# The first eight modulation units in four column strips of TensorE, with the fold in the turn

## The edit

`silu_c` is laid into a wider tile, `silu_w`, of 32 columns a chunk, of which 30 are zero. Chunk `k` is multiplied in the strip of 32 columns of the array that begins at 32 (k mod 4), and its result goes to the 32 PSUM partitions of the same number; so each unit leaves four partial sums, of two chunks each, on partitions 0, 32, 64 and 96 (and the next one each, for the context). `mod_rows` keeps all 128 partitions. The turn becomes a product of each 128 x 128 block of `mod_rows` with `fold`, 128 x 2, which has ones where the four partial sums of a group lie, so that it turns and adds them at once.

```diff
-        mod_rows = sb("mod_rows", [2, NMOD1 * UW], stack=x_in_stack)
+        mod_rows = sb("mod_rows", [P, NMOD1 * UW], stack=x_in_stack)
+        silu_w = sb("silu_w", [P, KC, COLS], stack=x_in_stack)
+        fold = sb("fold", [P, 2], stack=x_in_stack)
...
             dve.memset(ones[:, :], 1.0).then_inc(ones_ready, 1)
+            dve.memset(silu_w[:, :, :], 0.0).then_inc(silu_wide, 1)
...
+            dve.wait_ge(silu_ready, 1)
+            dve.wait_ge(silu_wide, 1)
+            dve.tensor_copy(silu_w[:, :, 0:2], silu_c[:, :, :]).then_inc(silu_wide, 1)
+            dve.wait_ge(ident_loaded, 16)
+            dve.tensor_reduce(fold[:, :], ident[:, :].rearrange("p (j c) -> p c j", c=COLS)[:, 0:2, :], AX.X, ALU.add)\
+               .then_inc(fold_ready, 1)
...
-                dve.tensor_copy(mod_rows[:, u * UW:(u + 2) * UW], ps[0:2, u // 2, :]).then_inc(mod_rows_ready, 1)
+                dve.tensor_copy(mod_rows[:, u * UW:(u + 2) * UW], ps[:, u // 2, :]).then_inc(mod_rows_ready, 1)
...
-            pe.wait_ge(silu_ready, 1)
+            pe.wait_ge(silu_wide, 2)
             for u in range(NMOD1):
                 n = UNIT[("mod", u)]
                 pe.wait_ge(loaded[slot(n)], loads(n))
                 for k in range(KC):
-                    ins = pe.matmul(ps[0:2, u // 2, (u % 2) * UW:(u % 2 + 1) * UW], silu_c[:, k, :], raw[:, slot(n), k, :],
-                                    start=(k == 0), stop=(k == KC - 1))
+                    a = k % STRIPS * COLS
+                    ins = pe.matmul(ps[a:a + COLS, u // 2, (u % 2) * UW:(u % 2 + 1) * UW], silu_w[:, k, :],
+                                    raw[:, slot(n), k, :], start=(k < STRIPS), stop=(k >= KC - STRIPS))
                 ins.then_inc(mods_done, 1)
+            pe.wait_ge(fold_ready, 1)
             for ch in range(2 * NMOD1):
                 pe.wait_ge(mod_rows_ready, ch // 4 + 1)
-                ins = pe.transpose(ps[:, 6, 2 * ch:2 * ch + 2], mod_rows[:, ch * P:(ch + 1) * P], ident[0:2, 0:2])
+                ins = pe.matmul(ps[:, 6, 2 * ch:2 * ch + 2], mod_rows[:, ch * P:(ch + 1) * P], fold[:, :],
+                                start=True, stop=True)
             ins.then_inc(mod1_turned, 1)
```

More of the change, by code:

```diff
@@ L44 @@
 NMOD1, NMOD2 = 8, 16
+COLS, STRIPS = 32, P // 32
 def hybrid_step_kernel(nc, x_prompt, x_sample, state_rglru, c, c_ctx, w_mod, b_mod, g_norm_mix, g_norm_ffn,
@@ L234, in hybrid_step_kernel @@
         vecs_turned, vecs_ready, silu_ready = sem("vecs_turned"), sem("vecs_ready"), sem("silu_ready")
+        silu_wide, fold_ready = sem("silu_wide"), sem("fold_ready")
         mods_done, mod1_ready = sem("mods_done"), sem("mod1_ready")
```

## The computation

```python
mod_ctx = jnp.einsum('d,dk->k', jax.nn.silu(c_ctx), w_mod[l]) + b_mod[l]
mod_lat = jnp.einsum('bd,dk->bk', jax.nn.silu(c), w_mod[l]) + b_mod[l]
...
shift1, scale1, gate1, shift2, scale2, gate2 = jnp.split(mod, N_MOD, axis=-1)
hn = _rmsnorm(x, p['g_norm_mix']) * (1 + scale1) + shift1
proj = jnp.einsum('bld,dk->blk', hn, p['w_in'])
...                      # pooling mixer, RG-LRU, w_out
x = x + gate1 * mix
hn2 = _rmsnorm(x, p['g_norm_ffn']) * (1 + scale2) + shift2
x = x + gate2 * _ec_moe(hn2, ...)   # 16 experts, expert choice
```

## Where the time went without the edit

| what | value |
|---|---|
| median of 3 runs | 1378.34 us (1376.8 to 1380.22) |
| the profiled execution | 1382.71 us, span 1380.9 us |
| mean granted clock of TensorE | 0.947 |
| TensorE busy | 1233.6 us, 89% of the span |
| VectorE busy | 1096.2 us, 79% |
| ScalarE busy | 628.0 us, 45% |
| modulation matmuls, line 1283 | 31.8 us busy, 128 records |

### One profiled run, no edit

One profiled execution on the slowest core, in us unless ns is written; L12 is line 12 of the kernel. 1 busy time (PEld: TensorE's weight loads), 2 busy tenths in 40 slices (PEclk: granted clock), 3 DMA queues, 4 the chain that ended last, 5 costly groups with the idle time before them and its releaser, 6 DMA issues.

```text
span 1380.9 us, 21567 instructions
## 1 busy us (share of the span) xinstructions
PE 1233.6 (89%) x8261; PEld 1081.9 (78%) x8261; DVE 1096.2 (79%) x1458; ACT 628.0 (45%) x671; POOL 263.8 (19%) x229
## 2 busy tenths in 40 slices
PE   5899688999899810999999999999999999999993
PEld 1465345555688710999999999999999999999993
DVE  2458899897546997688888888888888888888886
ACT  4315335442442220555555555555555555555562
POOL 2124340310011102001211211220220121121144
PEclk9999898999999955899999999999999999999997
DMA  9822210213533343579988988988998898898885
GB/s 327 271 63 96 92 61 31 91 62 101 220 120 110 124 165 108 165 251 278 286 256 284 298 251 279 278 276 274 278 287 264 277 289 254 285 296 249 282 278 184
DMA packets 251893, 291.44 MB, mean 211 GB/s; under 512 B 5968, under 2 KB 239648, under 8 KB 251472
## 3 DMA queue, kind: packets, MB, share of 16 engines
q1 hardware_dynamic: 239736, 255.95, 56.9%
q0 software_dynamic: 10592, 30.19, 8.5%
q10 hardware_dynamic: 1528, 4.81, 0.9%
HBM read 267.29 MB, written 23.63 MB: 211 GB/s over the span
## 4 chain that ended last, share of the span: by engine, by line
PE 58%; DVE 1%; DMA 0%; POOL 0%; ACT 0%; issue 0%; POOLq 0%; ACTq 0%; DVEq 0%
PE ps L1471 40%; PE ps L1473 15%; PE ps L1429 1%; PE ps L1442 1%; PE ps L1431 1%; DMA x_c<-h_rows,gi_ctx 0%; DVE split L1129 0%; POOL out_dram L790 0%; PE ps L1448 0%; DVE o_l L1202 0%; DVE xt L1172 0%; DVE o_c L1194 0%; DVE x_l L1259 0%; ACT junk L639 0%; DVE raw L1232 0%
## 5 line engine op out<-in xcount | busy, mean ns | idle before, releaser
L1471 PE MATMUL ps<-xt,split 128*128 128x288 f32 x2048 | 510.8, 344 | 2.8 <-DVE xt L1172 2.8
L1473 PE MATMUL ps<-xt,split 128*128 128x144 f32 x2048 | 472.1, 231 | 0.0
L1129 DVE TENSOR_TENSOR split<-raw,split 128x2048 fp32r<-128x2048 f32 x192 | 438.0, 2282 | 0.0
L577 ACT ACTIVATE split<-raw 128x2048 fp32r<-128x2048 f32 x192 | 367.1, 1913 | 148.3 <-PE ps L1473 148.3
L1473 PEld LDWEIGHTS ps<-xt,split 128*128 128x128 f32 x2048 | 394.7, 193 | 0.0
L1471 PEld LDWEIGHTS ps<-xt,split 128*128 128x128 f32 x2048 | 387.6, 189 | 2.8 <-issue 2.8
L1471 PE MATMUL ps<-hid,split 128*128 128x288 f32 x1024 | 254.8, 343 | 1.2 <-DVE hid L1134 1.2
L1473 PE MATMUL ps<-hid,split 128*128 128x144 f32 x1024 | 235.5, 230 | 0.0
L1329 PE MATMUL ps<-h_t,raw 128*128 128x384 f32 x576 | 197.4, 505 | 22.0 <-ACT r_a L508 19.8
L1473 PEld LDWEIGHTS ps<-hid,split 128*128 128x128 f32 x1024 | 196.4, 192 | 0.0
L1329 PEld LDWEIGHTS ps<-h_t,raw 128*128 128x128 f32 x576 | 112.8, 198 | 104.3 <-ACT r_a L508 24.4
(11 more groups left out here) (262 smaller groups left out, 1314.0 us busy)
## 6 DMA issues: line engine op xcount, KB each, us to landing
raw<-in_w_exp_gate_dram SPq DMA_DIRECT2D x64, 1024.0 KB, 5.1
raw<-in_w_exp_up_dram SPq DMA_DIRECT2D x64, 1024.0 KB, 5.1
raw<-in_w_exp_down_dram SPq DMA_DIRECT2D x64, 1024.0 KB, 5.7
raw<-in_w_mod_dram SPq DMA_DIRECT2D x24, 1024.0 KB, 11.4
raw<-in_w_in_dram SPq DMA_DIRECT2D x6, 1024.0 KB, 7.1
y_rows<-x POOLq DMA_DIRECT2D x9, 512.0 KB, 5.1
h_rows<-hn POOLq DMA_DIRECT2D x9, 512.0 KB, 3.0
raw<-y_rows SPq DMA_DIRECT2D x9, 512.0 KB, 4.8
```

Source lines behind the costliest of these rows:

```text
L577: act.activation(split[:, j % SPLIT, 0, :, :], raw[:, slot(MOE0 + j), :, :], ACT.Copy).then_inc(hi_done, 1)
L1129: dve.tensor_tensor(split[:, j % SPLIT, 1, :, :], raw[:, slot(MOE0 + j), :, :], split[:, j % SPLIT, 0, :, :].bitcast(f32), ALU.subtract).t ...
L1471: pe.matmul(out[:, 0:2 * CAP], split[:, j % SPLIT, 0, c, i * P:(i + 1) * P], src[:, c, :, :].rearrange("p h n -> p (h n)"), start=(c == 0) ...
L1473: ins = pe.matmul(out[:, 0:CAP], split[:, j % SPLIT, 1, c, i * P:(i + 1) * P], src[:, c, 0, :], start=False, stop=(c == KC - 1))
```

## Expected

The prediction took TensorE to set the time, with the loads close behind. It summed 7.0 - 2.75 (fold) - 2.3 (clock) to about 2 us gained, forecasting 1376.3 us, range 1371.5 to 1381.5.

## Measured

New time over old: 1.0029, so close to no change.

The changed kernel takes 1383.27 us (median of 9 runs, 1380.77 to 1385.52), the one before 1379.87 us (median of 9 runs, 1376.8 to 1381.95). The ratio is 1.0029, with a 95% interval of 1.0016 to 1.0042: it is slower by 2.2 to 5.8 us. The median of before was 1378.34 us with three runs, and is 1.5 us higher with nine.

What follows compares the result with a forecast made beforehand.

Steps and rivals of the forecast that it cites:

- TensorE sets the time until the loads do.: Modulation matmuls run 26.6 us without a gap from 22.46 us; overlapping strips shrink that until the loads, at 351 GB/s, bind.
- The last unit ends at 42.0 us, 7.0 us are removed.: Modulation: six units after unit 1, 3.0 us each, last landing near 40.5 us, ending 1.5 later, at 42.0 instead of 49.0.
- Strips overlap two to four times.: Modulation matmuls: seven units at 3.8 us each serially would overlap two to four times; no row showed how well.
- The fold adds 2.75 us at full clock.: Turn behind the last unit: 32 records with full 128x128 weights, 0.125 us each, take 4.0 us instead of 1.25.
- The clock costs 2.3 us, since full work should raise it soon.: Fold and transposes: starting at 1.2 GHz after waits for loads, they were charged 2.3 us.
- the slowest case: Clock stays half throughout: fold 8.0 us, transposes lose 5.6; 7.0 us saved against 12.4 lost, 1383.7 us; chance of slower 0.11.
- Within 0.3%, leaning to faster.: Whole kernel: about 2 us gained, 0.15%; chances 0.61 within 0.3%, 0.28 faster by over 0.3%, 0.11 slower.

## Looking back

### Why the prediction was wrong

The main cause of the slower kernel is TensorE's clock. The strips cut a modulation unit to 1.94 us while loads come 3.0 us apart, so the array waited for loads throughout and stayed at 1.2 GHz, and the work behind the last unit, which is on the path, ran at that rate: the fold took 6.85 us, where the same fold took 3.59 us when filler matmuls kept the array busy, and also 3.59 us behind the old serial matmuls. That is 3.26 us. The transposes behind it, slow at first, cost 1.46 us more. So the clock cost 4.7 us and the fold's larger weights 2.4 us, against 5.0 us won at the last unit: 2.1 us lost in the trace, 3.4 us by the medians, of which the traces leave 1.3 us open. Idle time is not the whole of what holds the clock down, though: with twelve fold products in the waits TensorE had no gap from 29.26 us, and the clock rose only near 40. By the medians the changed kernel (1383.27 us) took as long as the one with the fold's weights alone and the old serial matmuls (1383.46 us): what the strips won, the clock took.

- *TensorE sets the time until the loads do.* Right. The last unit ended 5.0 us earlier than before and it had waited for its load, 1.86 us.
- *The last unit ends at 42.0 us, 7.0 us are removed.* Mis-sized: it ended at 44.0 us. It landed at 42.14 us, not 40.5. The sum had six steps of 3.0 us from landing to landing; four were that, but from unit 1 to unit 2 it was 4.1 us and from unit 6 to unit 7 3.8. In these two the queue of the weights moved 1.35 and 1.32 MB at about 350 GB/s, against 1.05 MB, one unit, in a step of 3.0 us, and the last tile of the tokens added 0.09 MB to the first. So about 0.3 MB that wasn't the awaited unit's came in ahead of its end each time; why, the trace doesn't show. And 1.9 us of work at 1.2 GHz came after the landing, not 1.5.
- *Strips overlap two to four times.* Right. At 2.4 GHz a unit in strips, with the fillers in the waits, takes 1.01 us from its start to the next instruction (42.85 to 43.86). Serially it took 3.45 us, as VectorE's copies of two units came every 6.91 us. That is 3.4 times. The Trainium skill, page "TensorEngine Tiling (Array Packing)", section "Theoretical Speedup", gives up to 4 times where a dimension is at most 32; the trace here stays below that.
- *The fold adds 2.75 us at full clock.* Right: 2.41 us, with the fold alone and the old serial matmuls before it. That kernel was 3.2 us slower than before by the medians.
- *The clock costs 2.3 us, since full work should raise it soon.* This is the step that failed: the clock cost 4.7 us. The fold kept TensorE's row busy for 6.99 us, in 32 records without a gap, and the clock didn't rise in it: its weight loads last 288 to 339 ns from the first to the last, and most of the next four groups of transposes were slow too. The bound worked out for the slowest case, fold at 8.0 us and transposes losing 5.6, was nearer for the fold (6.85) and too high for the transposes (1.46). A slow group was put at 2.4 us, twice 1.20, and takes 1.9 us in a row, as two groups in 3.83 us show in the kernel with the strips and the old small turn. That is only 0.2 us above ScalarE's pace of 1.69, not 0.7; most of the 1.46 us, 0.96, is the later start of ScalarE behind the slow first group. What came lay between the sum and the bound that had been given as the strongest way to slower.
- *Within 0.3%, leaning to faster.* The ratio of 1.0029 lies just within 0.3%, but on the slower side, so the band was hit by luck. The sum had 7.0 - 2.75 - 2.3 = 2 us of gain; with the measured terms it is 5.0 - 2.4 - 4.7, a loss of 2.1. Two terms were each off by 2.0 and 2.4 us to the same side. The forecast of 1376.3 us is 7.0 us below the measured median, and the range ended 1.8 us below it: 4.1 us of the miss are in these terms, 1.5 in the median before, which three runs had given too low, and the rest, 1.3 us, is what no trace shows.

### What to carry to other kernels

When a change makes an engine faster than its loads, ask what its idle time does to its clock, and price all that follows on the path at the lower rate, not only the part that got faster. Where another engine sets the pace of what follows, only the slowness above that pace counts, and the later start. A reduction that is split over partitions has to be put together again; if that work stands behind the last load, it is paid in full, and 12 of its 16 pieces could have been done in the waits (with them there the transposes started at 45.7 us instead of 50.9). Check durations of one known shape against each other before trusting a clock column that reads 1.00.

### What the runs showed of the hardware

- A row of matmuls without a gap need not raise the clock: TensorE did fold matmuls for 6.99 us at 1.2 GHz, and the transposes behind them were still slow (records of 422 ns from 51.8 to 52.8 us); only some groups of transposes later were they fast (283 ns from 56.8 to 57.8 us). The serial unit matmuls before the change went from 634 to 379 ns within the first unit. With twelve fold products in the waits TensorE worked without a gap from 29.26 to 41.4 us, and unit matmuls in it still lasted 632 ns from 38 to 40 us; the next ones, from 42.07 us, lasted 379 ns.
- The clock can fall while TensorE has work without a gap. With fillers in the waits it had none from 42.85 to 50 us; the fold's records lasted 251 ns up to 47.3 us, then, in the transposes behind them, the granted clock was 0.53 in 48 to 50 us, and from 52 us 1.00 again. Behind the same fold after serial matmuls it stayed at 1.00 to 66 us. What decides between the two, these runs don't show.
- The fold took 3.59 us both behind strips at 2.4 GHz and behind serial matmuls, so going from strips back to the whole array cost nothing that the trace shows.
- The clock column read 1.00 in the changed kernel from 10 to 66 us, over matmuls of 634 ns up to 44 us. The first fall that it shows is in 66 to 68 us (0.72), behind the transposes.
